# First two B/C pieces loaded and multiplied ahead of the step-size piece, and the first group's step-size chain moved by some pieces

## The chip, the core and the metric

The kernel runs on one core of a Trainium2 chip. The metric is the device time of one execution in microseconds; lower is better. The kernel before took 2477.97 us (median of three runs, 2476.10 to 2478.22).

## What is computed

A trunk of two layers over a sequence of 256 tokens with 2048 channels, in float32. Layer 0 is a Mamba-2 mixer and a squared-ReLU MLP; layer 1 differential attention and another such MLP. The change touches the start of the Mamba-2 mixer alone:

```python
def mamba2_mixer(h, w_in, conv_w, conv_b, dt_bias, a_log, d_skip, out_norm_w, w_out):
    zxbcdt = h @ w_in                     # 2048 x 10304; h is x after an RMS norm
    z, xbc, dt = ...                      # 4096, 4096 + 2*8*128, 64 columns
    xbc = silu(causal_depthwise_conv(xbc, conv_w, conv_b))
    xs, bm, cm = ...                      # 64 heads of 64; B and C: 8 groups of 128
    dt = softplus(dt + dt_bias)
    a = -exp(a_log)
    y = ssd_scan(xs * dt, dt * a, bm, cm) # chunks of 64, decays from cumulative sums of dt * a
    ...
```

The 64 columns of dt are the step sizes of the 64 heads, one for each token. Everything that decays in the scan is made from them.

## The kernel before

Every large product is made in float32 out of reduced parts. A weight piece of 512 KB (128 partitions by 1024 elements) is loaded by SP's queue into one of four buffers (`load`, L288), copied by ScalarE to a high part (`hi`, L700, the copy is L705), subtracted by VectorE to a low part (`lo`, L1059, L1063), and multiplied by TensorE in three matmuls for each tile: high by high, high by low, low by high (`piece`, L385, matmuls L400 to L402). With a ring of four (`RING`) a load waits until the low part of the piece four before is made, and a copy until TensorE has used the piece four before. The pieces are numbered through the whole kernel: piece 0 is the step-size piece (the dt columns for all 2048 input channels, 64 columns of 16 row tiles, so runs of 256 bytes), pieces 1 to 20 belong to group 0 of the eight groups (`PER_GROUP = 20`, `IN0 = 1`). In a group, j counts its pieces: j = 0 to 3 are B and C (each 4 row tiles of 128 + 128 columns, runs of 512 bytes, a product of 24 matmuls of 256 columns into `aux[0]`), j = 4 to 11 are x (12 matmuls of 512 columns each, into `acc[0]`), j = 12 to 19 are z (into `acc[1]`). Text on the group calls them by j: "piece 9" is the one with j = 9.

Each engine runs its own hand-written order; semaphores tie them. Small steps are put behind the split or product of a piece by its j. At the start, TensorE turns x in four quarters as they land (`turn_x`, L408, 8 transposes each), ScalarE and VectorE make the high and low parts of x from them (L710, L1068; `x_split` counts the finished quarters), and behind the second quarter they also split the first weight piece. Then TensorE makes the step-size product (`dt_product`, L422, 48 matmuls at L429 to L431 into `acc[1]`), whose four parts each need one quarter of x, and enters group 0.

The chain from the step sizes in group 0 is, before: copy of the product (ScalarE, L736, j = 1), its transposes and those of the parameters (`turn_dt_and_params`, L440, TensorE, j = 1), x's mean square (x_squares on ScalarE, j = 0 and 1; GpSimd makes the root), bias and absolute value (VectorE, j = 2), exponential (ScalarE, j = 3), a logarithm by series in steps that wait on each other (VectorE, `start`, L1096, j = 3 to 7, ending with `da_made`), `decays` (L475, TensorE, j = 6, cumulative sums by matmuls L481 and L484), copies of them (ScalarE, L754 to L756, j = 8), a trip of the rows through memory by GpSimd (L1537, L1543, `row_in`), exponents (VectorE, L1241, j = 15), clamp and exponential (ScalarE, L838 at j = 17 and L844 at j = 19). Between them B and C of the group are turned (TensorE, j = 5), convolved (ScalarE j = 9, VectorE j = 9, L1153) and gated (ScalarE L819, VectorE L1244, j = 10).

Of the kernel before, what the change touches and what calls it, by code (L numbers as in the profile page):

```python
# [20 lines left out]
ACT = mybir.ActivationFunctionType  # L21
# [23 lines left out]
IN0 = 1  # L45
OUT0 = IN0 + GROUPS * PER_GROUP
UP0 = OUT0 + 4 * 16
PER_CHUNK = 64
# [53 lines left out]
class Chain:  # L102
# [25 lines left out]
    def leave(self, rounds):  # L128
        assert self.n == self.per, (self.n, self.per)
        self.base, self.n = 0, self.before + rounds * self.per  # L130


# [27 lines left out]
def trunk(nc, x, mlp_norm_w, w_up, w_down, ssm_norm_w, ssm_w_in, ssm_conv_w, ssm_conv_b, ssm_dt_bias,  # L160
# [3 lines left out]
    with ctx:  # L164
# [120 lines left out]
        def _(sp):  # L285
# [15 lines left out]

            w_in = ssm_w_in[0].rearrange("(k p) n -> p k n", p=P)
            for n in range(4):
                sp.dma_start(h[:, :, n * NB:(n + 1) * NB], x_v[:, :, n * NB:(n + 1) * NB]).then_inc(sem(f"x_in{n}"), 16)
                if n == 1:
                    load(Pos(0), 0, (w_in[:, :, 2 * INNER + 2 * GROUPS * P:],))
            sp.dma_start(dtb, ssm_dt_bias.to_broadcast([P, HEADS])).then_inc(sem("dtb_in"), 16)
# [11 lines left out]
            def group(g, first=False):  # L319
                pos = Pos(IN0, g, PER_GROUP)  # L320
                for j in range(4):
                    if first and j == 3:
                        param_rows()
                    load(pos, j, [w_in[:, 4 * j:4 * j + 4, one(g * P + (2 * INNER + i * GROUPS * P), P)] for i in range(2)])
                blocks(pos, 4, w_in, g * GC + INNER, 8)
                blocks(pos, 12, w_in, g * GC, 8)
# [57 lines left out]
        def _(pe):  # L384
# [37 lines left out]
            def dt_product(i):  # L422

                pe.wait_ge(sem("lo_made"), 1)
                pe.wait_ge(sem("x_split"), i + 1)
                o = acc[1][0:HEADS, 0, 0:SEQ]
                for k in range(4 * i, 4 * i + 4):
                    wh, wl = (v[:, 0, k * HEADS:(k + 1) * HEADS] for v in (whi, wlo))
# [58 lines left out]
            def group(g, first):  # L487
                pos = Pos(IN0, g, PER_GROUP)
                for j in range(PER_GROUP):
# [19 lines left out]
                    if j == 1 and first:  # L509
# [182 lines left out]
        def _(act_e):  # L692
# [36 lines left out]
            def start(j):  # L729

                if j == 0:
                    x_squares(0)
                if j == 1:
                    x_squares(1)
                    a.wait_ge(sem("w_used"), 1)
# [4 lines left out]
                if j == 3:  # L740
                    a.wait_ge(sem("dt_abs"), 1)
                    a.activation(dts[:, 2, :], dts[:, 1, :], ACT.Exp, scale=-1.0).then_inc(sem("dt_exp"), 1)
                if j == 4:

# [7 lines left out]
                if j == 8:  # L752
                    a.wait_ge(sem("decays_ready"), 1)
# [34 lines left out]
            def read_x_product(dst, ps, n):  # L788
# [3 lines left out]
                return ins  # L792

            def group(g, first, second=False):
                pos = Pos(IN0, g, PER_GROUP)
                for j in range(PER_GROUP):
                    hi(pos, j)
                    if first:
# [37 lines left out]
                    if j == 17:  # L836
                        a.wait_ge(sem("exponents"), g + 1)
                        a.activation(m0, m0, ACT.Relu, scale=-1.0).then_inc(sem("clamped"), 1)  # L838
                    if j == 19:
                        a.wait_ge(sem("x_conv_lin"), g * 4 + 2)  # L840
                        a.wait_ge(sem("bc_conv"), g + 1)
                        a.activation(th, cvx[:, 0:2, :], ACT.Tanh).then_inc(sem("x_tanh"), 1)
                        a.wait_ge(sem("clamped"), g + 1)
                        a.activation(m0, m0, ACT.Exp, scale=-1.0).then_inc(sem("decay_made"), 1)  # L844

# [210 lines left out]
        def _(v):  # L1056
# [39 lines left out]
            def start(j):  # L1096
# [3 lines left out]
                tm = lambda i: dts[:, i, :]  # L1100
                if j == 1:
                    v.wait_ge(sem("x_squared"), TT)
                    mean_eps(x_ss, x_ss, D, EPS).then_inc(sem("x_ms"), 1)
                if j == 2:
                    v.wait_ge(sem("x_rstd"), 1)
# [8 lines left out]
                    v.scalar_tensor_tensor(tm(1), tm(0), -1.0, tm(0), ALU.mult, ALU.max).then_inc(sem("dt_abs"), 1)  # L1114
                if j == 3:
# [3 lines left out]
                if j == 4:  # L1119
# [4 lines left out]
                if j == 5:  # L1124
                    for n in (13, 11, 9):
                        link(v.scalar_tensor_tensor(tm(7), tm(7), 1.0 / n, tm(6), ALU.add, ALU.mult))
                if j == 6:
                    for n in (7, 5, 3):
                        link(v.scalar_tensor_tensor(tm(7), tm(7), 1.0 / n, tm(6), ALU.add, ALU.mult))
                if j == 7:  # L1130
                    link(v.scalar_tensor_tensor(tm(7), tm(7), 1.0, tm(5), ALU.add, ALU.mult))
# [5 lines left out]
                if j == 8:  # L1137
                    lambda_sums()
                if j == 10:
                    v.wait_ge(sem("decays_read"), 1)  # L1140
# [84 lines left out]
            def group(g, first, second=False):  # L1225
                pos = Pos(IN0, g, PER_GROUP)
                for j in range(PER_GROUP):
                    lo(pos, j)
                    if j == 4 and not first and not second:
# [7 lines left out]
                    if j == 15:  # L1237
                        v.wait_ge(sem("row_in"), g * 16 + 16)
# [404 lines left out]
```

## Time and profile before

| | us |
|---|---|
| median of three runs | 2477.97 |
| profiled execution, device time | 2476.72 |
| its span | 2475.00 |
| TensorE busy | 2456.4 |
| VectorE busy | 1520.6 |
| ScalarE busy | 1208.3 |

The profile is of one execution. TensorE is busy in 99% of the span, by the profile's model of its ends. Times in the rows below count from the span's start. A row of the order of time gives start, duration, engine, line, operation, what it writes and reads, and in square brackets how long the engine was idle before it and what ended that; a row without brackets had no idle time worth the name before it. L numbers are lines of the kernel before.

### The profile page before, as it was taken

The numbers are of one execution on the slowest core, as the hardware profiler recorded it, in microseconds if no ns is written. First come the engines' busy times: TensorE is split into PE (matmuls) and PEld (weight loads), VectorE is DVE, ScalarE is ACT, GpSimd is POOL, SyncE is SP. The second block draws the span as 40 slices with busy tenths as digits, with TensorE's granted clock in tenths as the row PEclk, the third lists the DMA queues.
The fourth block names the chain that finished last, engine by engine and source line by source line (L and its number), as shares of the span: only waits on it lengthen the run. The fifth ranks groups of instructions, "written<-read, shape, count | busy, mean of one in ns | idle before, by whom it ended". The sixth has DMA issues, their size and how long they took to land.

```text
span 2475.0 us, 32609 instructions
## 1 busy us (share of the span) xinstructions
PE 2456.4 (99%) x11807; PEld 2051.2 (83%) x11807; DVE 1520.6 (61%) x1601; ACT 1208.3 (49%) x1461; POOL 212.6 (9%) x333
## 2 busy tenths in 40 slices
PE   8999999999999999999999999999999999999999
PEld 7888888888888888888888788888888888888887
DVE  5777777775565555555556756566665565565554
ACT  5566566654444344344444545555544444444443
POOL 1000000001011000010011100000110010010010
PEclk9999999999999999999999999999999999999999
DMA  7677777767778677687687665554887686786785
GB/s 215 196 206 207 205 203 204 207 196 234 220 221 251 192 229 229 191 231 225 194 243 238 209 204 163 169 169 164 261 237 219 197 241 211 209 240 198 218 236 167
DMA packets 284071, 522.72 MB, mean 211 GB/s; under 512 B 21358, under 2 KB 54480, under 8 KB 282944
## 3 DMA queue, kind: packets, MB, share of 16 engines
q1 hardware_dynamic: 264736, 457.87, 61.6%
q0 software_dynamic: 18944, 63.33, 9.4%
q8 instruction: 70, 1.15, 0.2%
q14 instruction: 33, 0.27, 0.0%
q10 hardware_dynamic: 288, 0.11, 0.0%
HBM read 491.80 MB, written 29.43 MB: 211 GB/s over the span
## 4 chain that ended last, share of the span: by engine, by line
PE 65%; issue 26%; DMA 5%; POOL 2%; DVE 1%; ACT 0%; SPq 0%; DVEq 0%; POOLq 0%; ACTq 0%
PE acc L400 13%; PE acc L402 13%; PE acc L401 13%; PE aux L402 7%; PE aux L400 7%; PE aux L401 7%; DMA spread<-work 4%; POOL work L1590 2%; PE aux L408 1%; PE aux L471 1%; DMA resid<-in_x 0%; DMA work<-spread 0%; PE acc L466 0%; DVE w_lo L1063 0%; PE aux L615 0%
## 5 line engine op out<-in xcount | busy, mean ns | idle before, releaser
L1063 DVE TENSOR_TENSOR w_lo<-w_raw,w_hi 128x1024 fp32r<-128x1024 f32 x865 | 1055.1, 1222 | 874.2 <-ACT w_hi L705 872.7
L705 ACT ACTIVATE w_hi<-w_raw 128x1024 fp32r<-128x1024 f32 x865 | 915.8, 1060 | 1159.1 <-PE acc L402 628.0
L400 PE MATMUL acc<-w_hi,stationary 128*128 128x512 f32 x1984 | 779.0, 393 | 3.6 <-DVE w_lo L1063 3.0
L402 PE MATMUL acc<-w_hi,stationary 128*128 128x512 f32 x1984 | 772.7, 389 | 0.0
L401 PE MATMUL acc<-w_lo,stationary 128*128 128x512 f32 x1984 | 772.4, 389 | 0.0
L400 PE MATMUL aux<-w_hi,stationary 128*128 128x512 f32 (+1 forms) x1600 | 596.1, 373 | 0.0
L402 PE MATMUL aux<-w_hi,stationary 128*128 128x512 f32 (+1 forms) x1600 | 595.3, 372 | 0.0
L401 PE MATMUL aux<-w_lo,stationary 128*128 128x512 f32 (+1 forms) x1600 | 595.2, 372 | 0.0
L400 PEld LDWEIGHTS acc<-w_hi,stationary 128*128 128x128 f32 x1984 | 372.5, 188 | 80.5 <-DVE w_lo L1063 3.4
L402 PEld LDWEIGHTS acc<-w_hi,stationary 128*128 128x128 f32 x1984 | 372.4, 188 | 78.2
L401 PEld LDWEIGHTS acc<-w_lo,stationary 128*128 128x128 f32 x1984 | 372.6, 188 | 75.7
L401 PEld LDWEIGHTS aux<-w_lo,stationary 128*128 128x128 f32 x1600 | 301.3, 188 | 52.7
L400 PEld LDWEIGHTS aux<-w_hi,stationary 128*128 128x128 f32 x1600 | 301.4, 188 | 52.5
L402 PEld LDWEIGHTS aux<-w_hi,stationary 128*128 128x128 f32 x1600 | 301.3, 188 | 52.3
L1585 POOL DMA_DIRECT2D spread<-work x44 | 31.9, 724 | 1179.3 <-DVE work L1273 1020.6
L1590 POOL DMA_DIRECT2D work<-spread x176 | 102.1, 587 | 170.2 <-DMA spread<-work 165.1
L1504 POOL TENSOR_TENSOR small<-small 128x2 f32<-128x2 f32 (+2 forms) x22 | 30.2, 1376 | 393.3 <-DVE small L1073 393.2
L1153 DVE SCALAR_TENSOR_TENSOR work<-aux,params,work 128x255 f32<-128x255 f32 (+1 forms) x144 | 58.2, 474 | 0.0
L1273 DVE STREAM_TRANSPOSE work<-work 128x1024 f32<-128x1024 f32 x32 | 39.9, 1246 | 2.7
L1323 DVE TENSOR_TENSOR stationary<-work,stationary 128x1024 fp32r<-128x1024 f32 x32 | 39.0, 1219 | 0.8 <-ACT stationary L895 0.8
L1286 DVE SCALAR_TENSOR_TENSOR stationary<-work,params,stationary 128x256 fp32r<-128x256 f32 x64 | 26.4, 480 | 15.4 <-ACT stationary L867 15.4
L895 ACT ACTIVATE stationary<-work 128x1024 fp32r<-128x1024 f32 x32 | 33.5, 1047 | 1.0 <-DMA work<-spread 1.0
(182 smaller groups left out, 900.2 us busy)
## 6 DMA issues: line engine op xcount, KB each, us to landing
w_raw<-in_w_up SPq DMA_DIRECT2D x256, 512.0 KB
w_raw<-in_w_down SPq DMA_DIRECT2D x256, 512.0 KB
w_raw<-in_ssm_w_in SPq DMA_DIRECT2D x129, 512.0 KB
w_raw<-in_ssm_w_out SPq DMA_DIRECT2D x64, 512.0 KB
w_raw<-in_w_kv SPq DMA_DIRECT2D x64, 512.0 KB
spread<-work POOLq DMA_DIRECT2D x44, 512.0 KB, 3.7
work<-spread POOLq DMA_DIRECT2D x176, 128.0 KB, 4.9
w_raw<-in_ssm_w_in SPq DMA_DIRECT2D x64, 256.0 KB
```

What stands on the lines that cost most here:

```text
L400: pe.matmul(o, xh, hi[:, k], start=start, stop=False)
L401: pe.matmul(o, xh, lo[:, k], start=False, stop=False)
L402: mm = pe.matmul(o, xl, hi[:, k], start=False, stop=stop)
L705: a.activation(whi[:, s, :], raw[:, s, :], ACT.Copy).then_inc(sem("hi_made"), 1)
L895: a.activation(st[:, RB + 4 * u:RB + 4 * u + 4, 0, :].rearrange("p k (b i) -> p k b i", i=32), channel_tiles[(T + u + 1) % 2], ACT.Copy).t ...
L1063: v.tensor_tensor(wlo[:, s, :], raw[:, s, :], whi[:, s, :].bitcast(F32), ALU.subtract).then_inc(sem("lo_made"), 1)
L1153: last[i] = v.scalar_tensor_tensor(dst[:, sh:], src[:, 0:SEQ - sh], conv_w(TAPS - 1 - sh, ct), dst[:, sh:], ALU.mult, ALU.add)
L1273: v.transpose(squares_t[parity].rearrange("p (t q k i) -> p t k q i", q=4, k=4, t=TT), src.rearrange("p t (k q i) -> p t k q i", k=4, q=4) ...
L1323: v.tensor_tensor(lo, channel_tiles[(T + u + 1) % 2], hi.bitcast(F32), ALU.subtract).then_inc(sem("turned_lo"), 1)
L1504: gp.tensor_tensor(out, in_, nhalf[:, 0:out.shape[1]], ALU.pow).then_inc(sem(signal), 1)
L1585: gp.dma_start(scratch.rearrange("t b c q f -> (b c) t (q f)"), squares_t[n % 2].rearrange("p (t f) -> p t f", t=TT)).then_inc(sem("spread ...
L1590: gp.dma_start(channels[n % 2][32 * q:32 * q + 32, :].rearrange("c (b f) -> c b f", f=P), scratch[:, :, :, q, :].rearrange("t b c f -> c ( ...
```

## The change

A constant `DT_AT = 2` says that the step-size piece takes place 2 in the order of pieces, and `spot(j, first)` gives the two B/C pieces that now come before it the places 0 and 1. SP loads the first B/C piece between the second and third quarter of x, where the step-size piece was, and the second B/C piece and then the step-size piece behind the fourth quarter. TensorE multiplies the two B/C pieces behind the turns of x, then makes the step-size product, then goes on with j = 2. ScalarE and VectorE split in that order. The steps of the chain are put behind other pieces of group 0:

| step | j before | j after |
|---|---|---|
| x's squares, ScalarE | 0, 1 | 3, 4 |
| copy of the step-size product, ScalarE | 1 | 5 |
| transposes of dt and the parameters, TensorE | 1 | 3 |
| copies of the parameters, ScalarE | 4 | 7 |
| bias and absolute value, VectorE | 2 | 7 |
| exponential, ScalarE | 3 | 8 |
| series, VectorE | 3, 4, 5, 6 | 9, 9, 10, 10 |
| end of it and `da_made`, VectorE | 7 | 11 |
| `decays`, TensorE | 6 | 9 |
| copies of the decays, ScalarE | 8 | 13 |
| factor to the chunk's end, VectorE | 10 | 14 |
| exponents, VectorE | 15 | 17 |
| clamp, ScalarE | 17 | 19 |
| exponential of the clamped, ScalarE | 19 | 0 of group 1 |

The diff, cut to its core (the moves of the table are all of the form shown for `decays`):

```diff
+DT_AT = 2
...
+def spot(j, first):
+
+    return j - 1 if first and j < DT_AT else j
...
+            def bc_load(g, j, first):
+                load(Pos(IN0, g, PER_GROUP), spot(j, first),
+                     [w_in[:, 4 * j:4 * j + 4, one(g * P + (2 * INNER + i * GROUPS * P), P)] for i in range(2)])
+
             for n in range(4):
                 sp.dma_start(h[:, :, n * NB:(n + 1) * NB], x_v[:, :, n * NB:(n + 1) * NB]).then_inc(sem(f"x_in{n}"), 16)
                 if n == 1:
-                    load(Pos(0), 0, (w_in[:, :, 2 * INNER + 2 * GROUPS * P:],))
+                    bc_load(0, 0, True)
+            bc_load(0, 1, True)
+            load(Pos(0), DT_AT, (w_in[:, :, 2 * INNER + 2 * GROUPS * P:],))
             sp.dma_start(dtb, ssm_dt_bias.to_broadcast([P, HEADS])).then_inc(sem("dtb_in"), 16)
...
-                pe.wait_ge(sem("lo_made"), 1)
+                pe.wait_ge(sem("lo_made"), DT_AT + 1)
...
-            for i in range(4):
-                mm = dt_product(i)
-            mm.then_inc(sem("w_used"), 1)
-
...
                     if j < 4:
-                        piece(pos, j, aux[0], 2 * P, RA + 4 * j, j == 0, j == 3)
+                        if first and j < DT_AT:
+                            pe.wait_ge(sem("x_split"), 2)
+                        if first and j == DT_AT:
+                            for i in range(4):
+                                mm = dt_product(i)
+                            mm.then_inc(sem("w_used"), 1)
+                        piece(pos, spot(j, first), aux[0], 2 * P, RA + 4 * j, j == 0, j == 3)
...
-                    if j == 6 and first:
+                    if j == 9 and first:
                         pe.wait_ge(sem("par_made"), 2)
                         decays()
...
-                    hi(pos, j)
+                    if first and j == DT_AT:
+                        hi(Pos(0), DT_AT)
+                    if not (first and j == 0):
+                        hi(pos, spot(j, first))
```

## Rows read from the trace of the kernel before

**Rows 1.** The page, section 1: busy time of TensorE.

```profile
PE 2456.4 (99%) x11807; PEld 2051.2 (83%) x11807; DVE 1520.6 (61%) x1601; ACT 1208.3 (49%) x1461; POOL 212.6 (9%) x333
```

**Rows 2.** Order of time, TensorE, 14 to 48 us: start, duration, what.

```profile
14.82 1.97 PE L408 MATMUL aux<-ident,resid 128*128 128x128 f32 x8 [5.93 <-DMA resid<-in_x]
...
18.25 0.56 PE L429 MATMUL acc<-stationary,w_hi 128*64 128x256 f32 x1
...
24.30 0.28 PE L400 MATMUL aux<-w_hi,stationary 128*128 128x256 f32 x1
...
30.15 0.33 PE L444 MATMUL acc<-ident,work 64*128 64x64 f32 x2
...
36.84 0.40 PE L400 MATMUL acc<-w_hi,stationary 128*128 128x512 f32 x1
...
42.31 0.60 PE L408 MATMUL aux<-ident,work 128*128 128x128 f32 x4
42.66 0.48 PE L400 MATMUL acc<-w_hi,stationary 128*128 128x512 f32 x1
...
45.59 0.65 PE L481 MATMUL aux<-work 128*64 128x128 f32 x4
...
47.53 0.47 PE L400 MATMUL acc<-w_hi,stationary 128*128 128x512 f32 x1
```

**Rows 3.** DMA queues, 3 to 5 us: packets, MB, share of 16 engines.

```profile
q1 hardware_dynamic: 289, 0.56, 89.1%
```

**Rows 4.** The same view, 5 to 7 us.

```profile
q1 hardware_dynamic: 1142, 0.54, 95.3%
```

**Rows 5.** The same view, 15 to 17 us.

```profile
q1 hardware_dynamic: 1070, 0.54, 94.8%
```

**Rows 6.** Order of time, ScalarE: copies to high parts.

```profile
11.90 1.06 ACT L705 ACTIVATE w_hi<-w_raw 128x1024 fp32r<-128x1024 f32 x1 [1.41 <-DMA w_raw<-in_ssm_w_in]
...
20.07 1.08 ACT L705 ACTIVATE w_hi<-w_raw 128x1024 fp32r<-128x1024 f32 x1
...
39.84 1.06 ACT L705 ACTIVATE w_hi<-w_raw 128x1024 fp32r<-128x1024 f32 x1 [0.96 <-PE acc L402]
```

**Rows 7.** Order of time, SP: issues of x's third and fourth quarter.

```profile
2.43 4.56 SPq L304 DMA_DIRECT2D resid<-in_x  x2
```

**Rows 8.** Stretches of 1 us: busy by engine, TensorE's granted clock, DMA share, GB/s.

```profile
12.00:13.00 1.00, 0.00 (x0) 0.00 (x0) 0.19 (x2) 0.96 (x1) 0.00 (x0) 0.75 0.67 239
19.00:20.00 1.00, 1.00 (x10) 1.00 (x9) 1.00 (x3) 1.00 (x4) 0.00 (x0) 0.84 0.88 245
```

**Rows 9.** Order of time, VectorE, 21 to 55 us.

```profile
21.81 1.22 DVE L1063 TENSOR_TENSOR w_lo<-w_raw,w_hi 128x1024 fp32r<-128x1024 f32 x1
...
32.51 0.22 DVE L1117 TENSOR_SCALAR work<-work 128x128 f32<-128x128 f32 x1
...
34.90 0.28 DVE L1120 TENSOR_TENSOR work<-work 128x128 f32<-128x128 f32 x1
...
36.13 1.23 DVE L1063 TENSOR_TENSOR w_lo<-w_raw,w_hi 128x1024 fp32r<-128x1024 f32 x1
37.27 0.94 DVE L1126 SCALAR_TENSOR_TENSOR work<-work 128x128 f32<-128x128 f32 x3
...
50.76 2.43 DVE L1153 SCALAR_TENSOR_TENSOR work<-aux,params,work 128x255 f32<-128x255 f32 x6
53.10 1.22 DVE L1063 TENSOR_TENSOR w_lo<-w_raw,w_hi 128x1024 fp32r<-128x1024 f32 x1
54.23 0.69 DVE L1244 SCALAR_TENSOR_TENSOR work<-work 128x512 f32<-128x512 f32 x1
```

**Rows 10.** Order of time, GpSimd: issue of the load of the decay rows.

```profile
50.70 0.58 POOL L1543 DMA_DIRECT2D work<-decay_rows  x1 [1.65 <-DMA decay_rows<-work]
```

**Rows 11.** DMA issues, 0 to 60 us: KB each, us to landing.

```profile
work<-decay_rows POOLq DMA_DIRECT2D x1, 1024.0 KB, 7.1
```

**Rows 12.** Order of time, VectorE: the exponents.

```profile
64.46 2.29 DVE L1241 TENSOR_TENSOR work<-work,colv 128x2048 f32<-128x2048 f32 x1
```

More of the change, by code:

```diff
@@ L320, in group @@
                 pos = Pos(IN0, g, PER_GROUP)
-                for j in range(4):
+                for j in range(DT_AT if first else 0, 4):
                     if first and j == 3:
                         param_rows()
-                    load(pos, j, [w_in[:, 4 * j:4 * j + 4, one(g * P + (2 * INNER + i * GROUPS * P), P)] for i in range(2)])
+                    bc_load(g, j, first)
                 blocks(pos, 4, w_in, g * GC + INNER, 8)
@@ L427, in dt_product @@
                 for k in range(4 * i, 4 * i + 4):
-                    wh, wl = (v[:, 0, k * HEADS:(k + 1) * HEADS] for v in (whi, wlo))
+                    wh, wl = (v[:, Pos(0).slot(DT_AT), k * HEADS:(k + 1) * HEADS] for v in (whi, wlo))
                     pe.matmul(o, wh, st[:, RA + k, 0, :], start=k == 0, stop=False)
@@ L508, in group @@
                         turn_x_back(g - 1)
-                    if j == 1 and first:
+                    if j == 3 and first:
                         turn_dt_and_params()
-                    if j == 6 and first:
+                    if j == 9 and first:
                         pe.wait_ge(sem("par_made"), 2)
@@ L729, in start @@
             def start(j):
-                if j == 0:
+                if j == 3:
                     x_squares(0)
-                if j == 1:
+                if j == 4:
                     x_squares(1)
-                    a.wait_ge(sem("w_used"), 1)
+                if j == 5:
+                    a.wait_ge(sem("w_used"), DT_AT + 1)
                     a.activation(dtT[0:HEADS, :], acc[1][0:HEADS, 0, 0:SEQ], ACT.Copy).then_inc(sem("dtT_made"), 1)
@@ L739, in start @@
                     a.activation(alog, alog, ACT.Exp).then_inc(sem("a_made"), 1)
-                if j == 3:
+                if j == 8:
                     a.wait_ge(sem("dt_abs"), 1)
                     a.activation(dts[:, 2, :], dts[:, 1, :], ACT.Exp, scale=-1.0).then_inc(sem("dt_exp"), 1)
-                if j == 4:
+                if j == 7:
                     a.wait_ge(sem("par_turned"), 1)
@@ L751, in start @@
                     a.activation(lam_s, lam_s, ACT.Exp).then_inc(sem("lam_exp"), 1)
-                if j == 8:
+                if j == 13:
                     a.wait_ge(sem("decays_ready"), 1)
@@ L792, in read_x_product, with decay @@
                 return ins
+            def decay(g):
+                a.wait_ge(sem("clamped"), g + 1)
+                a.activation(m0, m0, ACT.Exp, scale=-1.0).then_inc(sem("decay_made"), 1)
             def group(g, first, second=False):
@@ L835, in group @@
                                          bias=conv_b(ct), scale=conv_w(3, ct)).then_inc(sem("x_tap"), 1)
-                    if j == 17:
+                    if j == (19 if first else 17):
                         a.wait_ge(sem("exponents"), g + 1)
@@ L842, in group @@
                         a.activation(th, cvx[:, 0:2, :], ACT.Tanh).then_inc(sem("x_tanh"), 1)
-                        a.wait_ge(sem("clamped"), g + 1)
-                        a.activation(m0, m0, ACT.Exp, scale=-1.0).then_inc(sem("decay_made"), 1)
+                    if j == 19 and not first:
+                        decay(g)
+                    if j == 0 and second:
+                        decay(g - 1)
             group(0, True)
@@ L1100, in start @@
                 tm = lambda i: dts[:, i, :]
-                if j == 1:
+                if j == 5:
                     v.wait_ge(sem("x_squared"), TT)
                     mean_eps(x_ss, x_ss, D, EPS).then_inc(sem("x_ms"), 1)
-                if j == 2:
+                if j == 7:
                     v.wait_ge(sem("x_rstd"), 1)
@@ L1114, in start @@
                     v.scalar_tensor_tensor(tm(1), tm(0), -1.0, tm(0), ALU.mult, ALU.max).then_inc(sem("dt_abs"), 1)
-                if j == 3:
+                if j == 9:
                     v.wait_ge(sem("dt_exp"), 1)
@@ L1118, in start @@
                     link(v.reciprocal(tm(4), tm(3)))
-                if j == 4:
+                if j == 9:
                     link(v.tensor_tensor(tm(5), tm(2), tm(4), ALU.mult))
@@ L1123, in start @@
                     link(v.scalar_tensor_tensor(tm(7), tm(7), 1.0 / 15, tm(6), ALU.add, ALU.mult))
-                if j == 5:
+                if j == 10:
                     for n in (13, 11, 9):
                         link(v.scalar_tensor_tensor(tm(7), tm(7), 1.0 / n, tm(6), ALU.add, ALU.mult))
-                if j == 6:
+                if j == 10:
                     for n in (7, 5, 3):
                         link(v.scalar_tensor_tensor(tm(7), tm(7), 1.0 / n, tm(6), ALU.add, ALU.mult))
-                if j == 7:
+                if j == 11:
                     link(v.scalar_tensor_tensor(tm(7), tm(7), 1.0, tm(5), ALU.add, ALU.mult))
@@ L1138, in start @@
                     lambda_sums()
-                if j == 10:
+                if j == 14:
                     v.wait_ge(sem("decays_read"), 1)
@@ L1227, in group @@
                 for j in range(PER_GROUP):
-                    lo(pos, j)
+                    if first and j == DT_AT:
+                        lo(Pos(0), DT_AT)
+                    if not (first and j == 0):
+                        lo(pos, spot(j, first))
                     if j == 4 and not first and not second:
@@ L1236, in group @@
                               for i in range(2)])[1].then_inc(sem("bc_conv_lin"), 1)
-                    if j == 15:
+                    if j == (17 if first else 15):
                         v.wait_ge(sem("row_in"), g * 16 + 16)
```

## Prediction

> **What bounds the kernel now.** I read the busy times of the page first: TensorE works 2456.4 of 2475.00 us [rows 1]. Of the 18.6 us in which it does not, the reader finds one piece of note in TensorE's order of time [rows 2]: it waits 5.93 us for the third quarter of x, until 14.82. From there to 47.53 no row of it carries an idle time. So outside the start only the number of matmuls sets the time, and the change keeps that number. What can move is when the unbroken stream of matmuls begins, and whether new holes are cut into it. I therefore follow two things: the queue of transfers ahead of 14.82, and the moments at which ScalarE and VectorE must have something ready in the new order.
>
> **The change, part by part.**
>
> *1. The pause at 14.82 is not filled.* The two early B/C products stand behind all four turns of x on TensorE, so the wait for x's third quarter stays; only its length can change. It depends on what is loaded ahead of that quarter: before, the step-size piece (512 KB in runs of 256 bytes), after, the first B/C piece (512 KB in runs of 512 bytes). Cost by packets: in 3 to 5 us SP's queue moves 289 packets, nearly all of 2 KB, in 89.1% of 16 engines' 2 us, so 0.891 x 32 / 289 = 98.7 ns each [rows 3]. In 5 to 7 us it moves 1142 packets with 0.54 MB; that makes 138 of 2 KB and 1004 of 256 bytes, and the small ones take (0.953 x 32 - 13.6) / 1004 = 16.8 ns [rows 4]. In 15 to 17 us 1070 packets of mostly 512 bytes take 0.948 x 32 / 1070 = 28.4 ns [rows 5]. The step-size piece is then 2048 x 16.8 / 16 = 2.15 us, the B/C piece 1024 x 28.4 / 16 = 1.82 us: 0.33 us less. If every 256-byte packet cost 19 ns it would be 0.6 us less; this is my estimate of the upper end by packets. By the clock the gap is larger: ScalarE could split the step-size piece only at 11.90 [rows 6], some 5 us after TensorE had the second quarter of x (its turns are over by 14.82 - 5.93 = 8.89 and took 3.7 us for two quarters, without a wait between). Against 1.8 us that would be 3.2 us. SP's issue of the next x quarters takes 4.56 us for two, behind that piece [rows 7], which speaks for some of it. But the other queues (the broadcasts from GpSimd, the taps from ScalarE) share these engines in the same stretch and stay where they are. Bounds 0 to 3.2 us; I take -0.6 us, near the packets.
>
> The Trainium skill ("DMA: Bandwidth & Descriptors", Specifications) gives 512 bytes as the least transfer for full rate, below which the engines read, modify and write. The trace agrees in direction only: the same 512 KB take 2.15 us of packets at 256 bytes against 1.82 at 512. Were the loss as large as the rule can be read, the sum would be rival B's, not the forecast's.
>
> *2. Second B/C piece: a new wait of 1.35 us.* TensorE starts its first product at 18.25, at half clock until about 19.3 [rows 2, 8]. The first B/C product (24 matmuls) follows there. Two such products take 24.30 to 30.15, so 0.12 us per matmul; at half clock 0.24. About 5 run at 0.24, 19 at 0.12: over at 21.7. The second piece is split into high and low parts behind the last quarter of x, as the first was before: ScalarE's copy stands at 20.07 [rows 6] and VectorE's subtraction from 21.81 to 23.03 [rows 9]. Before, the whole step-size product (18.25 to 24.30) hid this. Now TensorE waits from 21.7 to 23.05: +1.35 us, 0.9 to 1.8 with the clock's change some half a microsecond off. The data are there: the piece stands in the queue where the first B/C piece stood. The step-size piece is split next: two copies and subtractions on, by 24.3, before TensorE has done the second product (23.05 + 2.9 = 26.0). The loads of the third and fourth pieces have 5.9 us of step-size product ahead of them. Nothing more here. Matmuls that ran at half clock are other ones, but as many.
>
> *3. Turning dt and the parameters, and x's squares.* The same transposes, two pieces later, and their copies with them. The dt copy on ScalarE waits for a product finished some 3 us before the fourth B/C product is; x's squares (2 us each) move behind the splits of pieces that are needed later. ScalarE has no matmul of TensorE waiting on it here: 0.
>
> *4. The decays: a new wait of 1.9 us.* This is the part with weight. Before, TensorE comes to them at 45.59 with no idle time [rows 2]. Now they stand behind piece 9, and need da, which VectorE makes behind piece 11's subtraction. Count from the end E of piece 5 (before 42.31), since piece 9's copy on ScalarE waits for its buffer until then. ScalarE's copy of a piece starts 0.25 us after the buffer is free (39.84 [rows 6], the piece before is over at 36.84 + 2.74 = 39.58 [rows 2]) and lasts 1.06; VectorE begins at E + 1.4. Then in its order: subtraction of piece 9 1.14 (36.13 to 37.27), the six taps of B and C 2.34 (50.76 to 53.10), the two link steps and a subtraction 2.39 (32.51 to 34.90), which is also the subtraction of piece 10, the four next steps 1.23 (34.90 to 36.13), the B/C gate 0.6, six polynomial steps 2 x 0.97, the subtraction of piece 11 1.14, the last four 1.2 as the four above [rows 9]. Sum 1.4 + 1.14 + 2.34 + 2.39 + 1.23 + 0.6 + 1.94 + 1.14 + 1.2 = 13.4. TensorE from E: transposes 0.35 (42.31 to 42.66), four pieces at 2.735 (half of 36.84 to 42.31), drain 0.2: 11.5 [rows 2]. So it waits 13.4 - 11.5 = 1.9 us, whenever E falls. Between 1.0 and 2.6: the polynomial steps are chained, and each could be 0.05 us off. Queued behind the wait on TensorE: the decays and piece 10; on ScalarE the copies of the decays, behind piece 13's split, and on VectorE nothing that TensorE needs before piece 14.
>
> *5. What hangs on the decays.* They end at 45.59 + 8.2 + 0.75 + 1.9 + 1.94 = 58.4 (before 47.53). GpSimd issues the load of the rows 3.2 us later (before 50.70 [rows 10]), at 61.6, and it lands 7.1 us on [rows 11], at 68.7. VectorE adds them behind piece 17 now, two pieces later than at 64.46 [rows 12]: 64.46 + 5.5 + 2.65 = 72.6. Cover 3.9 us; if it were gone, VectorE would hold the last splits of the group, which are made some 2 pieces ahead of TensorE, so a further 5 us of delay would go before it costs. The clamp moves behind piece 19 on ScalarE, its exponential into the next group, whose product with the mask comes one piece on, with TensorE three pieces behind. 0. SP's queue: two more pieces stand ahead of the dt bias and of the parameter rows, which are needed at 37 us or later; 0.
>
> **Sum.** -0.6 + 1.35 + 1.9 = +2.65 us. The profiled execution took 2476.72 us, of which 2475.00 are its span; 2476.72 + 2.65 = 2479.37. The median of the runs is 1.25 us above the profiled one, so I forecast 2480.6 us.
>
> **Rivals.** *B, x comes early.* The small packets and the blocked issue held x by 3.2 us: -3.2 + 1.35 + 1.9 = 0.0, 2478.0 us. For it: 4.56 us for two issues [rows 7]. Against: the packets' own time. *C, the waits are not there.* VectorE gets through, and the pause at the second B/C piece is covered: only -0.6, 2477.4. Against: the subtraction's place at 21.81 to 23.03 is fixed by the last quarter of x; the 13.4 us of chain leave 1.9 to find. *D, the clock falls (the other side).* The stream of matmuls has no hole before; now it has two. In the trace one idle time of 5.93 us put TensorE from 2.4 to 1.2 GHz, the granted clock is at half from within 12 to 13 us until within 19 to 20 [rows 8], about 6.8 us. Another such stretch costs half of itself, 3.4 us: 2480.6 + 3.4 = 2484.0. It decides if a pause of 1.4 to 1.9 us is enough; the fall came some 3.6 us into the idle time, so I think not. *E, it does better than said:* the whole 5.93 us goes and no wait comes; 2472.0. Part 1 excludes it but for the order of transfers.
>
> On D the Trainium skill ("TensorE: Matmul & The Clock Gate", A second HAM failure mode) tells of a kernel whose short idles between groups of matmuls made the clock go down and up again; by that rule D's 3.4 us would be paid. No row here shows a short pause, so it stays a rival.
>
> **How the numbers follow.** Forecast (both waits, a small gain) 0.55; B 0.18; C 0.13; D 0.10; E 0.01; other things slower, such as the rows' load, 0.03. All of A to C lie between 2476.5 and 2483; with D's middle the range is 2476.5 to 2484.0. About 0.2% (5 us) is what a measurement of this kernel can tell from no change: below 2473.0 0.02, above 2482.9 0.11, within 0.87.
>
> **What would show it.** TensorE's order of time after: the turn of x's third quarter at about 14.2, not 14.82 (11.6 for B); an idle time of 1.35 us ahead of the second B/C product, put down to VectorE's subtraction; an idle time of about 1.9 us ahead of the decays' first matmul, put down to a small step of VectorE; no other within the first 120 us. Granted clock at full from 20 us on (D: a second stretch at half). TensorE's busy time unchanged at 2456. It would be wrong if x landed at another time, or VectorE began piece 9 earlier or later than 1.4 us behind piece 5.

## The result, and the profile after

| | before | after |
|---|---|---|
| median, 14 runs each | 2477.85 us | 2483.06 us |
| lowest and highest | 2475.34, 2478.70 | 2479.63, 2487.59 |
| profiled execution | 2476.72 us | 2482.76 us |
| its span | 2475.0 us | 2480.9 us |

The ratio is 1.0023, 95% interval 1.0016 to 1.0030: the change makes the kernel slower by 5.2 us in the medians, where I forecast 2.65. The single times of the changed kernel lie 8 us apart, those of the kernel before 3.4.

Nearly all of the difference (5.5 of the 5.9 us between the two profiled spans) is there after the first 65 us. These are TensorE's waits, in the first 140 us of the changed kernel (what waited, for whom, total, times, longest):

```profile
PE aux L422 <- DMA resid<-in_x: 6.8, 1, 6.8
PE acc L428 <- DMA work<-in_ssm_norm_w: 3.7, 1, 3.7
PE aux L491 <- DVE work L1161: 2.0, 1, 2.0
PE aux L414 <- DVE w_lo L1089: 1.8, 1, 1.8
PE acc L422 <- DMA resid<-in_x: 1.2, 1, 1.2
```

The third and fourth line are new. The same places in TensorE's order of time, changed kernel (to be read beside [rows 2]):

```profile
15.34 1.97 PE L422 MATMUL aux<-ident,resid 128*128 128x128 f32 x8 [6.77 <-DMA resid<-in_x]
...
18.54 0.37 PE L414 MATMUL aux<-w_hi,stationary 128*128 128x256 f32 x1
...
23.45 0.36 PE L414 MATMUL aux<-w_hi,stationary 128*128 128x256 f32 x1 [1.78 <-DVE w_lo L1089]
...
26.40 0.28 PE L443 MATMUL acc<-stationary,w_hi 128*64 128x256 f32 x1
```

```profile
57.69 0.62 PE L491 MATMUL aux<-work 128*64 128x128 f32 x4 [2.05 <-DVE work L1161]
...
59.81 0.77 PE L414 MATMUL acc<-w_hi,stationary 128*128 128x512 f32 x1
...
64.02 0.59 PE L540 MATMUL aux<-work 128*128 128x256 f32 x2
```

The reader sees three things. The wait for x did not shrink (15.34 for 14.82). There are two holes where the kernel before had none. And the one piece between 59.81 and 64.02 took 4.2 us, where a piece takes 2.74: the matmuls in it are slow. The granted clock says why; stretches of 1 us with the busy times and, after the engines, TensorE's granted clock, DMA share and GB/s:

```profile
58.00:59.00 1.00, 1.00 (x10) 0.83 (x8) 0.93 (x4) 0.00 (x0) 0.00 (x0) 1.00 0.88 295
59.00:60.00 1.00, 1.00 (x9) 1.00 (x8) 1.00 (x1) 0.00 (x0) 0.00 (x0) 0.69 0.73 209
60.00:61.00 1.00, 1.00 (x4) 0.81 (x4) 0.21 (x1) 0.81 (x3) 0.24 (x1) 0.50 0.81 199
61.00:62.00 1.00, 1.00 (x4) 0.80 (x3) 0.00 (x0) 0.00 (x0) 0.37 (x1) 0.50 0.96 309
62.00:63.00 1.00, 1.00 (x4) 0.78 (x3) 0.00 (x0) 0.00 (x0) 0.00 (x0) 0.61 0.68 143
63.00:64.00 1.00, 1.00 (x6) 0.82 (x5) 0.00 (x0) 0.00 (x0) 0.00 (x0) 1.00 0.96 365
```

TensorE stood still for 2.05 us until 57.69, worked again, and some 1.7 us later its granted clock went from 2.4 to 1.2 GHz for (0.31 + 0.50 + 0.50 + 0.39) / 0.5 = 3.4 us. The decays cost 2.12 us instead of 1.94, the piece behind them 4.2 instead of 2.75: 1.6 us in all.

The account of the profiled executions, as the lag of the changed kernel behind the kernel before at the same work: at the end of the step-size and the first two B/C products 31.85 - 30.15 = 1.7 us, behind the turns of B and C 44.48 - 42.66 = 1.8, at the decays 57.69 - (45.59 + 3 x 2.735) = 3.9, at the first product of B with C 64.02 - 58.5 = 5.5. At the first load of group 1's rows it is still 5.5 (117.23 against 111.75), at the end 5.9. The last 0.4 us come from near 1420 us, where both kernels wait once for a weight piece: the changed kernel waits 1.1 us less there (1.85 for 2.98), but its clock falls behind the wait (0.91 as the mean of 1420 to 1440 us, so 1.8 us lost) and that of the kernel before does not.

### The profile page after: what moved, and what is told of

Its sections match the earlier page's. It is cut to its first block, busy times and chain, and to the rows that moved or that the text cites. A ratio compares the mean times of both kernels' runs of the same rounds, so it can differ in the third digit from the quotient of the medians.

```text
span 2480.9 us, 32609 instructions
## 1 busy us (share of the span) xinstructions
PE 2458.9 (99%) x11807; PEld 2053.1 (83%) x11807; DVE 1520.7 (61%) x1601; ACT 1208.5 (49%) x1461; POOL 213.1 (9%) x333
## 4 chain that ended last, share of the span: by engine, by line
PE 65%; issue 26%; DMA 5%; POOL 2%; DVE 1%; ACT 0%; SPq 0%; DVEq 0%; POOLq 0%; ACTq 0%
PE acc L414 13%; PE acc L415 13%; PE acc L416 13%; PE aux L414 7%; PE aux L415 7%; PE aux L416 7%; DMA spread<-work 4%; POOL work L1619 2%; PE aux L422 1%; PE aux L481 1%; DMA resid<-in_x 0%; DVE w_lo L1089 0%; DMA work<-spread 0%; PE acc L476 0%; ACT w_hi L721 0%
```

## The experiments

Every comparison is with the kernel before on the same chip. "Above" and "below" are differences of medians.

**1. Decays one piece later.** The changed kernel with

```diff
-                    if j == 9 and first:
+                    if j == 10 and first:
                         pe.wait_ge(sem("par_made"), 2)
                         decays()
```

> The changed kernel with one move: TensorE makes the decays behind piece 10 instead of piece 9. My theory (two waits of 1.78 and 2.05 us, and behind the second one a stretch at half clock that costs 1.6 us): VectorE has da ready at 57.5 us, TensorE comes to the decays only at about 58.6, so the wait of 2.05 us is gone and, with it, the stretch at half clock behind it; about 2.0 to 3.7 us faster than the changed kernel, 1.8 to 2.6 us above the kernel before, and the single times spread less than the 8 us of the changed kernel (2479.6 to 2487.6). Rival, the wait was only a cover (something else, such as the trip of the rows through memory, now ends last): no faster than 1 us, with a new idle time of TensorE behind piece 14. Rival, the clock's fall has nothing to do with that wait: 2.0 us faster, and a second stretch at half stays.

Measured: 2480.04 us, 3.0 above the kernel before (1.0009, 1.0000 to 1.0018), single times 2478.3 to 2482.8. TensorE's longest waits, whole execution:

```profile
PE aux L422 <- DMA resid<-in_x: 6.4, 1, 6.4
PE acc L428 <- DMA work<-in_ssm_norm_w: 3.8, 1, 3.8
PE acc L414 <- DVE w_lo L1089: 2.8, 1, 2.8
PE acc L422 <- DMA resid<-in_x: 0.9, 1, 0.9
PE aux L414 <- DVE w_lo L1089: 0.6, 1, 0.6
```

No wait stands at the decays (L491), and none has come behind them; the 2.8 us are a wait near 1420 us that every version has. The changed kernel is 5.2 above, this one 3.0: 2.2 us back, near the lower end of the 2.0 to 3.7 expected, and a little outside the 1.8 to 2.6 us above the kernel before. The two intervals just touch (1.0016 to 1.0030 and 1.0000 to 1.0018), so the times alone would show this gain barely; the trace, in which the wait is gone and none has come, makes the rival of a cover fall. No stretch at half speed stands behind 22 us of the first group either: the matmuls of a piece are 0.23 us apart throughout. The times spread over 4.5 us instead of 8.

**2. Second B/C piece split ahead of x's fourth quarter.** The changed kernel with, on ScalarE (and the same with `lo` on VectorE),

```diff
-                if i == 1:
-                    hi(Pos(0), 0)
+                if i in (1, 2):
+                    hi(Pos(0), i - 1)
...
-                    if not (first and j == 0):
+                    if not (first and j < 2):
                         hi(pos, spot(j, first))
```

> The changed kernel with the split of the second B/C piece (ScalarE's copy, VectorE's subtraction) ahead of that of x's fourth quarter instead of behind it. My theory: its low part is ready at about 21.8 instead of 23.4 us, TensorE's idle time ahead of the second B/C product falls from 1.78 to 0.3 us or so, the fourth quarter's parts are ready at 23.5, 5 us before the step-size product needs them; 1.4 us faster than the changed kernel, the wait at the decays stays at 2.0 us because it is counted from piece 5. Rival, the data of that piece land late: ScalarE waits for the transfer and the idle time stays above 1 us. Rival, the wait moves on to the step-size piece: a new idle time at 26 us.

Measured: 2481.80 us, 4.7 above (1.0019, 1.0010 to 1.0028). The wait ahead of the second product is gone and that at the decays stays:

```profile
21.12 0.36 PE L414 MATMUL aux<-w_hi,stationary 128*128 128x256 f32 x1 [0.22 <-DVE w_lo L1089]
...
55.38 0.62 PE L491 MATMUL aux<-work 128*64 128x128 f32 x4 [2.05 <-DVE work L1161]
```

The piece's data were there: ScalarE copied it at 18.02 without a wait. The cause of the wait is thus the order of the splits, as forecast. In the medians only 0.5 of the expected 1.4 us came back, less than these 11 runs can tell apart. The profiled execution (2477.78) is one of the two fastest and has no stretch at half clock behind its 2.05 us wait, while nine of the eleven lie at 2480.5 to 2484.0. I read this from the distance of the matmuls, 0.23 us behind the wait against 0.43 in the changed kernel, since the clock column of this profile shows 1.00 even at 14 to 18 us, where the eight transposes of x's third quarter take 1.97 us (1.03 in run 6, at full clock). From the decays to the first product of B with C it is 4.8 us here and 6.3 in the changed kernel. The same wait comes with and without the fall.

**3. Both edits.**

> The changed kernel with both edits of the two runs before. My theory, the whole loss is the two waits, the later x (0.5 us) and the clock: 0.5 to 1.0 us above the kernel before, single times spread as narrowly as its own (3 us), no stretch at half clock behind 20 us of the first group. Rival, something else is lost, such as weights that come later: 2 us or more above the kernel before.

Measured: 2478.51 us, 1.4 above (1.0006, 0.9997 to 1.0015), single times 2475.9 to 2481.1, those of the kernel before beside them 2474.9 to 2480.2. So the two waits and what hangs on them are 3.8 of the 5.2 us, and what is left cannot be told from no change. The intervals of this kernel and of the changed one do not touch, so the 3.8 us are there in the times themselves. A little more may be left than the 0.5 to 1.0 expected; it isn't resolved. No stretch at half stands in the first group behind 20 us.

**4. What holds x: the bytes ahead?** The kernel before, with the step-size piece loaded behind all four quarters of x, and split behind the fourth (on ScalarE and VectorE alike):

```diff
             for n in range(4):
                 sp.dma_start(h[:, :, n * NB:(n + 1) * NB], ...)
-                if n == 1:
-                    load(Pos(0), 0, (w_in[:, :, 2 * INNER + 2 * GROUPS * P:],))
+            load(Pos(0), 0, (w_in[:, :, 2 * INNER + 2 * GROUPS * P:],))
...
-                if i == 1:
+                if i == 3:
                     hi(Pos(0), 0)
```

> The kernel before with the load of the step-size piece behind all four quarters of x instead of between the second and the third, and its split behind that of the fourth. Theory one, bytes ahead in SP's queue hold the third quarter: it lands at about 10 us instead of 14.8, the turns of x are over by 13, and the step-size product starts when its piece is split, at about 15.5 instead of 18.25; 2 to 3 us faster than the kernel before, unless TensorE's wait for that piece costs clock. Theory two, the other queues (GpSimd's broadcasts, ScalarE's taps) hold it, since neither 256-byte nor 512-byte runs ahead of it changed much: the third quarter lands at 12 us or later, the step-size piece at 15 or later and its product starts at 18 or later; within 1 us of the kernel before, or slower.

Measured: 2481.50 us, 4.4 above (1.0019, 1.0010 to 1.0028). TensorE's waits:

```profile
PE acc L428 <- DVE w_lo L1062: 4.5, 1, 4.5
PE acc L413 <- DMA work<-in_ssm_norm_w: 3.7, 1, 3.7
PE aux L407 <- DMA resid<-in_x: 2.3, 1, 2.3
```

The third quarter comes at 11.03, 3.8 us earlier, so the first half of theory one holds. But the fourth came only at 13.98, and the step-size piece, split behind it, was ready at 20.43, not 15.5. TensorE waited 4.5 us for it, and from 20.43 it ran at half speed, its matmuls 0.21 us apart instead of 0.11 until 26.5 (the clock column of this profile shows 1.00 there too, so the distance decides). The product starts 2.2 us later than in the kernel before and takes longer, which uses up all that the earlier x gave and 4.4 us more; my number for the product's start was wrong, since I had left out the split of the fourth quarter ahead of it.

**5. What holds x: GpSimd's broadcasts?** The kernel before, with the order of SP's loads as it was, and

```diff
-            for i, v in enumerate((lam_q1, lam_k1, lam_q2, lam_k2)):
-                gp.dma_start(lamv[:, i, :], v.to_broadcast([P, HD])).then_inc(sem("lam_in"), 16)
-            gp.dma_start(alog, ssm_a_log.to_broadcast([P, HEADS])).then_inc(sem("alog_in"), 16)
-            gp.dma_start(dskip[:, :], ssm_d.to_broadcast([P, HEADS])).then_inc(sem("dskip_in"), 16)
...
+            gp.wait_ge(sem("x_in3"), 16)
+            gp.dma_start(alog, ssm_a_log.to_broadcast([P, HEADS])).then_inc(sem("alog_in"), 16)
+            for i, v in enumerate((lam_q1, lam_k1, lam_q2, lam_k2)):
+                gp.dma_start(lamv[:, i, :], v.to_broadcast([P, HD])).then_inc(sem("lam_in"), 16)
+            gp.dma_start(dskip[:, :], ssm_d.to_broadcast([P, HEADS])).then_inc(sem("dskip_in"), 16)
             gp.wait_ge(sem("x_ms"), 1)
```

> The kernel before with GpSimd's six broadcast loads (lambda vectors, a_log, d) issued only when x's fourth quarter has landed. If those loads held x (GpSimd's queue has 58.9% of the engines' time in 7 to 9 us, SP's 30.9%): x's third quarter lands at about 13 us instead of 14.8, 1.5 to 2 us faster than the kernel before. If only the bytes ahead in SP's queue held it (the run with x first brought that quarter 3.8 us earlier): the third quarter lands at 14.5 or later and the time is within 0.5 us.

Measured: 2473.06 us, 4.85 below the kernel before (0.9980, 0.9971 to 0.9989).

```profile
10.71 1.97 PE L408 MATMUL aux<-ident,resid 128*128 128x128 f32 x8 [1.94 <-DMA resid<-in_x]
```

The pause of 5.93 us [rows 2] is 1.94. Both numbers go past what I had expected (the third quarter at about 13 us, 1.5 to 2 us gained). The same two microseconds, 7 to 9 us, of the DMA queues (packets, MB, the packets' times added up as a share of 16 engines, which can pass 100%; q1 is SP's, q0 GpSimd's, q10 ScalarE's). Before:

```profile
q0 software_dynamic: 67, 0.14, 58.9%
q1 hardware_dynamic: 501, 0.13, 30.9%
q10 hardware_dynamic: 111, 0.04, 10.5%
```

Changed kernel:

```profile
q0 software_dynamic: 65, 0.14, 60.6%
q1 hardware_dynamic: 282, 0.15, 31.1%
q10 hardware_dynamic: 107, 0.04, 7.7%
```

Kernel before with the broadcasts late:

```profile
q1 hardware_dynamic: 994, 0.47, 110.1%
q10 hardware_dynamic: 118, 0.04, 11.7%
q0 software_dynamic: 73, 0.00, 3.1%
```

The times of some 66 packets of GpSimd's queue add up to six tenths of all engines' time, about 0.28 us each (0.589 x 32 / 67), and SP's queue had a third. Without them SP's queue moves 0.47 MB in that stretch instead of 0.13. What run 4 took from the queue were bytes, what this one took were those packets; both bring the third quarter 4 us forward, but this one leaves the weights where they were. The step-size product starts at 13.75 instead of 18.25, with nothing missing behind it, and the work up to the turns of dt is done 5.0 us earlier (25.14 for 30.15). Why the packets cost so much isn't shown, nor why the engines are nearly idle in a part of this stretch in the two slow cases (share 0.14 to 0.30 from 8.4 to 9 us before, 0.20 from 8.1 to 8.5 us in the changed kernel).

The Trainium skill ("DMA: Bandwidth & Descriptors", Queues, rings and completion order) says that each DMA engine goes round between the queues it has work for and drains a whole packet of one before it switches to the next. With few long packets beside many short ones the queue of the long ones would get most of the time, and the shares above are of that kind. No view here shows the turns themselves, and the counts are far from one for one (67 packets beside 501), so this fits and isn't shown.

**6. The pause filled.** Run 3's kernel with the first B/C product between TensorE's second and third turn of x, both B/C pieces split behind x's second quarter:

```diff
             for i in range(4):
                 turn_x(i)
+                if i == 1:
+                    pe.wait_ge(sem("x_split"), 2)
+                    piece(Pos(0), 0, aux[0], 2 * P, RA, True, False)
```

> The changed kernel with both edits (decays behind piece 10, second B/C piece split early) and the first B/C product moved between TensorE's second and third turn of x, so that it fills the pause in which TensorE waits for x; both B/C pieces are split behind x's second quarter. My theory: the product runs from about 13.2 us at half clock (24 matmuls, 5.8 us), the turns after it end at 20.5 to 22, no wait of TensorE after that; 0.5 to 1.5 us faster than the kernel with both edits alone, so 0 to 1 us above or below the kernel before. Rival: the product at half clock costs more than the pause gave, the second B/C piece is split late and holds ScalarE, TensorE waits behind x's fourth quarter; slower than the kernel with both edits.

Measured: 2479.64 us, 1.7 above (1.0006, 0.9997 to 1.0015); not faster than run 3's kernel, and against my theory there are new waits:

```profile
13.24 0.55 PE L414 MATMUL aux<-w_hi,stationary 128*128 128x256 f32 x1 [4.57 <-DVE w_lo L1094]
...
17.45 1.03 PE L422 MATMUL aux<-ident,resid 128*128 128x128 f32 x8
...
19.93 0.36 PE L414 MATMUL aux<-w_hi,stationary 128*128 128x256 f32 x1 [0.57 <-DVE w_lo L1094]
...
24.53 0.33 PE L443 MATMUL acc<-stationary,w_hi 128*64 128x256 f32 x1 [1.49 <-DVE w_lo L1094]
```

The product begins at 13.24, when its low part is ready, so only the last 2 us of the pause can be filled, and the turns of x, on which the next splits hang, come 2 us later. What the product gains the step-size piece's split gives back (1.49 us). The rival that I had named is seen as well: ScalarE, whose next copy is that of the second B/C piece, waited 5.84 us for its transfer, until 17.46.

**7. The pause filled, broadcasts late.**

> The kernel of the run before this one, with the broadcasts late as well. If the broadcasts hold the transfers at the start, x and the second B/C piece land 1.5 us earlier and it is about 1.5 us faster than that run and the fastest of all; if not, within 0.5 us of it.

Measured: 2478.88 us, 1.0 above (1.0006, 0.9997 to 1.0015), where I had expected the fastest of all. The first product still starts at 13.26, and TensorE now passes by an x that is there: the wait ahead of it is 4.58 us, that ahead of the step-size product 2.30. With x early the fill is a loss of its own: this kernel is 5.8 us above the kernel before with late broadcasts (run 5, on the same chip).

**8. The wait at the decays made longer.** The changed kernel with `j == 8` for `j == 9` at the decays.

> The changed kernel with the decays one piece earlier on TensorE, behind piece 8, so that its wait for VectorE's da is longer by one piece's 2.73 us. My theory, the wait is all of its price and the clock falls in or behind it: idle time 4.8 us, time 2.7 us above the changed kernel plus up to 2 us for a fall that now comes in every execution, so 2485 to 2488 with the kernel before at 2477.5. Rival, the rest of the group absorbs such a wait: less than 1.5 us slower than the changed kernel. On the clock: if short waits of TensorE have no part in it, no stretch at half clock stands behind the wait of this run.

Measured: 2489.59 us, 11.7 above (1.0043, 1.0030 to 1.0057), single times 2486.5 to 2489.8.

TensorE's wait at the decays, and the stretches of 2 us around it:

```profile
PE aux L491 <- DVE work L1161: 4.8, 1, 4.8
```

```profile
54.00:56.00 2.00, 0.00 (x0) 0.00 (x0) 1.86 (x5) 0.05 (x1) 0.00 (x0) 1.00 0.76 251
56.00:58.00 2.00, 0.34 (x2) 0.37 (x3) 1.90 (x6) 0.00 (x0) 0.00 (x0) 0.61 0.29 38
58.00:60.00 2.00, 2.00 (x10) 1.67 (x9) 0.90 (x3) 0.00 (x0) 0.00 (x0) 0.50 0.75 244
60.00:62.00 2.00, 2.00 (x10) 1.90 (x10) 0.00 (x0) 0.00 (x0) 0.00 (x0) 0.50 0.81 238
62.00:64.00 2.00, 2.00 (x8) 1.57 (x7) 0.00 (x0) 0.00 (x0) 0.00 (x0) 0.69 0.03 9
```

The wait is 4.77 us as counted, nothing of it is absorbed, and the stretch at half is twice as long, 6.8 us. It costs 3.4 us of full clock, 0.6 of it while TensorE still waits (the clock fell at 56.4, the wait ended at 57.66). The rest of the group is 9.2 us behind the kernel before (the load of group 1's rows at 120.99 against 111.75). That is 1.8 ahead of piece 6, 4.8 for the wait, and 2.6 left, about what the clock costs. The time is above the 2485 to 2488 expected. Some 3 us more of that profile's span come near 1420 us, where it waits 0.8 and 3.9 us instead of once 3.0 and the clock falls too.

**9 to 11. The change where the broadcasts are late.** Three runs on one chip: the changed kernel with both edits and late broadcasts; the changed kernel as it is with late broadcasts; the kernel before with late broadcasts again.

> The changed kernel with both edits (decays behind piece 10, second B/C piece split early) and GpSimd's broadcasts late. My theory, the broadcasts' price is the same in either order of pieces: x's third quarter at about 10.7 us, 4 to 5 us faster than the kernel with both edits alone, within 1 us of the kernel before with late broadcasts (2473.1). Rival, the change pays once x comes early, since two ready B/C pieces then lie behind the turns: 1 us or more faster than the kernel before with late broadcasts. Rival, with x early the second B/C piece is the one that lands last: a wait of 1 us or more ahead of the second product, and 1 to 3 us slower than it.

> The changed kernel as it is, with the broadcasts late: the change measured on a start that the broadcasts do not hold. Against the kernel before with late broadcasts the waits of 1.8 us (second B/C product) and 2.05 us (decays, counted from piece 5 and so independent of x) stay: 4 to 6 us slower than that, so 2477 to 2479. Rival, the waits are covered when x is early: less than 2 us slower.

> The kernel before with the broadcasts late once more, beside the two runs above on the same chip: 4 to 5.5 us faster than the kernel before if the first measurement of it holds; within 2 us of the kernel before if that was the execution's chance.

| | median, us | to the kernel before | ratio, 95% interval |
|---|---|---|---|
| change, both edits, late | 2473.42 | -4.3 | 0.9988, 0.9979 to 0.9997 |
| change, late | 2478.09 | +0.3 | 1.0002, 0.9993 to 1.0011 |
| before, late | 2473.58 | -4.2 | 0.9985, 0.9976 to 0.9994 |

The broadcasts are worth 4 to 6 us in each of these three orders of pieces (5.2 to 0.3, 1.4 to -4.3, 0 to -4.2 and -4.85). In the fourth, the filled pause of runs 6 and 7, they are worth only 0.8 (1.7 to 1.0), since TensorE there is still busy with the first product when x lies ready. How much the kernel before gains differs with the execution: in the second profile the clock rose later (matmuls 0.21 us apart until 16.5), and the turns of dt come 3.6 us earlier instead of 5.0. The change costs 4.5 us on the early x, much as the 5.2 on the late one, and its two waits are there:

```profile
PE aux L491 <- DVE work L1161: 2.0, 1, 2.0
PE aux L414 <- DVE w_lo L1089: 1.4, 1, 1.4
PE aux L422 <- DMA resid<-in_x: 1.2, 1, 1.2
```

```profile
52.63 0.62 PE L491 MATMUL aux<-work 128*64 128x128 f32 x4 [2.05 <-DVE work L1161]
...
54.54 0.48 PE L414 MATMUL acc<-w_hi,stationary 128*128 128x512 f32 x1
```

This wait too has no fall behind it, the matmuls of the next piece are 0.23 us apart.

With both edits it is as fast as the kernel before with late broadcasts, 0.2 us apart: two B/C pieces ahead of the step-size piece bring nothing, even with x early. The simplest version that beats both kernels is the kernel before with its broadcasts late, measured twice.

## Why the prediction was right, and where it was not

**The frame held.** TensorE's stream is unbroken behind the start, so each hole is paid in full: the run with the longer wait paid all of it, those with the waits taken out got them back. The measured time lies inside the range, 2.5 us above the forecast, and on the slower side, as forecast; that it passes the bound of 5 us had only 0.11. That it does lie inside is in part due to rival D: without D the prediction had everything between 2476.5 and 2483, which the measured 2483.06 just leaves, and the forecast itself had nothing for the clock. The size of the change, 5.2 us, is nearly twice the 2.65 of the sum.

**Part 4, the decays: right in place and size.** Forecast 1.9 us, measured 2.05. That the wait doesn't depend on when piece 5 ends held as well: TensorE comes out of it at 57.69, 55.38 and 52.63 in the changed kernel, in run 2 and with late broadcasts, and waited 2.05 us each time. The count of VectorE's queue, 13.4 us from the end of piece 5, came out at 57.54 - 44.12 = 13.4. The steps stand in the changed kernel's VectorE as they were added up:

```profile
45.55 1.23 DVE L1089 TENSOR_TENSOR w_lo<-w_raw,w_hi 128x1024 fp32r<-128x1024 f32 x1 [0.69 <-ACT w_hi L721]
46.69 2.43 DVE L1179 SCALAR_TENSOR_TENSOR work<-aux,params,work 128x255 f32<-128x255 f32 x6
49.03 0.22 DVE L1143 TENSOR_SCALAR work<-work 128x128 f32<-128x128 f32 x1
...
51.51 1.23 DVE L1089 TENSOR_TENSOR w_lo<-w_raw,w_hi 128x1024 fp32r<-128x1024 f32 x1
...
55.20 1.22 DVE L1089 TENSOR_TENSOR w_lo<-w_raw,w_hi 128x1024 fp32r<-128x1024 f32 x1
...
57.25 0.29 DVE L1161 SCALAR_TENSOR_TENSOR work<-dt,work 128x128 f32<-128x128 f32 x1
```

**Part 2, the second B/C piece: right in place, a bit small.** 1.35 forecast, 1.78 measured, inside the 0.9 to 1.8 given. The clock rose at about 18.4 us instead of 19.3, so the first product was done earlier and the wait longer; in the execution of run 1 the clock rose later, about 21 us, and the wait was 0.62. What the start loses is steadier than either: behind the turns of B and C the lag is 1.8 us in the changed kernel and 1.7 in run 1 (44.35 for 42.66).

**Part 1, x's arrival: the step that failed.** I priced what stands ahead of x by the packets of SP's own queue, and took -0.6. It was +0.5 in the profile, and the five profiles with the changed order of loads and early broadcasts (15.34, 15.08, 14.57, 14.96, 15.17 for the third quarter, mean 15.0) scatter about the 14.82 of the one profile of the kernel before: no gain, and no loss that they can show. The prediction named the other queues and then left them out of the price, because they "stay where they are". GpSimd's queue held x; run 5, which moves it away and leaves the weights in their place, shows it: x comes 4.1 us earlier (10.71). That the weights' 512 KB ahead of x count too is shown by run 4 (11.03), but what the change does to them, runs of 512 bytes for runs of 256, gave nothing. Rival B's 3.2 us were to be had, but from GpSimd's queue and not by this change.

**Parts 3 and 5: right, nothing is lost there.** The rows' load was issued at 64.98, not 61.6: 1.4 us of it because the decays ended later than I had them (59.8 for 58.4), 2.0 because the store ahead took longer (GpSimd waited 3.6 us for it, 1.65 before [rows 10]); the exponents began at 75.38 behind their piece without an idle time [rows 12]. The cover was enough.

**Rival D: came in part, and was rated too low.** I argued that the fall in the trace before came 3.6 us into an idle time and that 2 us would not do. The profile of the changed kernel has the fall behind a wait of 2.05 us, at a price of 1.6 us instead of 3.4. Those of run 2 and of the changed kernel with late broadcasts have the same wait and no fall. The trace before had a case that the prediction left out, a wait of 2.98 us near 1420 us without a fall; at the same place the changed kernel's clock fell behind 1.85 us. So it differs from execution to execution, and adds to some times and not to others. On what it hangs isn't shown. That the changed kernel's times spread over 8 us and those with the decays' wait taken out over 4.5 and 5.2 us fits it, though the times alone don't prove the cause. Forecast and measured differ by 2.5 us: in the profiles the first three products end 1.7 us late instead of 0.75, which is parts 1 and 2, the decays' wait is 0.15 longer, and the rest is of the size of the clock's part.

The rule of the Trainium skill that was set against the forecast ("TensorE: Matmul & The Clock Gate", A second HAM failure mode) was nearer to what came than my argument from the one long pause. The trace agrees in part: the skill tells of many short idles, here the clock fell behind a single one, of 2.05 us in the changed kernel and of 4.77 us in run 8, and two other profiles with 2.05 us have no fall.

## What to carry to other kernels

When a chain on VectorE is moved behind later pieces, count its whole queue from the last event that TensorE itself releases, and compare with what TensorE still has to do: the difference is a wait that no delay elsewhere changes. A first wait for data is to be read by the shares of all queues in its stretch, not by the bytes of its own: here six small broadcasts, landed by 13.5 us and first used at 26.97, cost nearly as much as the whole change. In a stream that has no hole, price a new hole of 2 us with a share of the clock's fall (here 1.6 us a fall, in one of three profiles). And where the clock column of a profile shows full clock, look at the distance of equal matmuls before you believe it: in several profiles here it shows 1.00 where they are twice as far apart.

## What was not expected of the hardware

- The times of 65 to 67 packets of GpSimd's queue, some 2 KB each, add up to 59 to 61% of the 16 engines in 7 to 9 us, about 0.28 us each; SP's packets of 2 KB took 0.1 us in 3 to 5 us. Moving six loads (320 KB written) off that stretch gave 4.2 to 4.85 us in the kernel before.
- A wait of 2.05 us was followed by 3.4 us at 1.2 GHz in one execution and by none in two others; with one of 4.77 us the clock was down for 6.8 us, from 1.2 us before its end.
- Near 1420 us every version has a wait of 1.8 to 3.9 us for a weight piece, behind which the clock fell in seven of the thirteen profiles (the changed kernel among them, the kernel before not), at a price of about 1.8 us. It may be one more source of the spread of 3 to 6 us that the kernel before has itself.
